# One level of Strassen's algorithm for five products of each layer of the first block

### What is the reference?

```python
proj = x @ w_in[l]                                        # x: 256 x 1024
q, k, v, cb, cc, cu, qm, gates = jnp.split(proj, IN_SPLITS, axis=-1)
...
y_attn = diff_attention(q, k, v, lam, lam_init, diff_subln_g[l])   # 256 x 1024
y_conv = short_gated_conv(cb, cc, cu, conv_w[l])                   # 256 x 512
y_mem = memory_attention(qm, mem, w_mem_kv[l])                     # 256 x 512
g = jax.nn.sigmoid(gates.reshape(B, S, N_BRANCH, D))
merged = (g[:, :, 0] * (y_attn @ w_br_attn[l])
          + g[:, :, 1] * (y_conv @ w_br_conv[l])
          + g[:, :, 2] * (y_mem @ w_br_mem[l]))
mix = merged @ w_out[l]
x = layer_norm(DEEPNORM_ALPHA * x + mix, ln1_g[l], ln1_b[l])
f = grouped_moe(x.reshape(B * S, D), ...)                 # 16 experts
x = layer_norm(DEEPNORM_ALPHA * x + f, ln2_g[l], ln2_b[l])
```

### Which lines change?

The five products are split in halves by tokens (two of 128), by the 1024 features summed over, and by the two weight tiles of 512 columns. Seven products of 128 tokens x 512 x 512 take the place of eight. VectorE makes four sums of blocks of the input (`row_sum`) and four sums of blocks of the weight tiles, in place in the ring (`tile_sum`), and combines the seven results (`unit`). The gates and the merged rows are held in token layout; the merged rows are transposed back for the output projection. ScalarE copies the first product out of its bank, and takes the sigmoid of the gates from SBUF. Two tiles are released together. In layer 1 the scaling of the context tokens is done one chunk at a time among the keys. The order in which tiles are loaded is not changed.

```diff
+            def unit(src, sums, summed=0, waits=(), between=None, last_but_one=None):
+
+                wa, wb = (slot(next_tile(), DC, 512) for half in range(2))
+                lo, hi, first, second = slice(0, KH), slice(KH, DC), slice(0, P), slice(P, T)
+                n = C.next("unit_read", 6) - 6
+
+                def product(b, rows, w):
+                    free(b)
+                    for k in range(KH):
+                        ins = mm(bank[b][:], rows[:, k, :], w[:, k, :], start=(k == 0), stop=(k == KH - 1))
+                    return ins
+
+                def tile_sum_ready():
+                    pe.wait_ge(s_tile_sums, C.next("tile_sums"))
+
+                def handed(ins, b, nth):
+                    ins.then_inc(s_full["dve"], 1)
+                    last[b] = (s_unit_read, n + nth)
+
+                product(0, src[:, lo, first], wa[:, lo, :]).then_inc(s_full["act"], 1)
+                last[0] = (s_first, C.next("first"))
+                handed(product(1, src[:, hi, first], wa[:, hi, :]), 1, 1)
+                if between:
+                    between()
+                if summed:
+                    pe.wait_ge(s_row_sums, summed)
+                handed(product(3, sums[:, 12:16, :], wb[:, hi, :]), 3, 4)
+                tile_sum_ready()
+                handed(product(5, sums[:, 0:4, :], wa[:, lo, :]), 5, 5)
+                tile_sum_ready()
+                handed(product(2, sums[:, 8:12, :], wb[:, lo, :]), 2, 3)
+                tile_sum_ready()
+                handed(product(6, sums[:, 4:8, :], wb[:, hi, :]), 6, 2)
+                if last_but_one:
+                    last_but_one()
+                tile_sum_ready()
+                handed(product(4, src[:, hi, second], wa[:, hi, :]), 4, 6)
+                used(2)
+
+            def token_blocks(src):
+
+                w = slot(next_tile(), CC, D)
+                for tc in range(TC):
+                    for half in range(2):
+                        b = ring_bank("dve")
+                        for k in range(CC):
+                            ins = mm(bank[b][:], src[:, k, tc * P:tc * P + P], w[:, k, 512 * half:512 * half + 512],
+                                     start=(k == 0), stop=(k == CC - 1))
+                        full(ins, b, "dve")
+                used()
+
+            def turned_merged(tc, half):
+
+                pe.wait_ge(s_merged, C.next("merged"))
+                transposes([merged[:, tc, (4 * half + j) * P:(4 * half + j + 1) * P] for j in range(4)],
+                           ring_bank("act"), "act")
+                return last[(turn["act"] - 1) % 2]
...
-                token_product(X)
-                token_product(X)
+                unit(X, x_sums1, summed=3 * l + 1)
                 tile_features(X, T, "act")
                 tile_features(X, T, "act")
                 tile_features(X, T, "dve")
-                tile_features(X, T, "act")
-                tile_features(X, T, "act")
+                unit(X, x_sums1)
                 release()
                 pe.wait_ge(s_conv, C.next("conv"))
-                tile_features(cbT, T, "dve", kc=CC, width=D)
+                token_blocks(cbT)
...
-                for t in range(2):
-                    w = slot(next_tile(), DC, 512)
-                    for c in range(4):
-                        feature_product(w, c, X, T, "act")
-                        if t + c == 0:
-                            for hp in range(HEADS // 2):
-                                norm_sums([view(2048 + 512 * hp, 512)], 512, mean_v, 4 + hp % 2, s_square)
-                    used()
-                wait_read("dve")
-                tile_features(ymT, T, "dve", kc=CC, width=D)
-                tile_features(X, T, "act")
-                tile_features(X, T, "act")
+
+                def head_sums():
+                    for hp in range(HEADS // 2):
+                        norm_sums([view(2048 + 512 * hp, 512)], 512, mean_v, 4 + hp % 2, s_square)
+
+                unit(X, x_sums2, summed=3 * l + 2, between=head_sums)
+                token_blocks(ymT)
+                unit(X, x_sums2)
                 release()
                 pe.wait_ge(s_attn_out, C.next("attn_out"))
-                tile_features(oT, T, "dve")
-                tile_features(oT, T, "dve")
-
+                turned = []
+                unit(oT, o_sums, summed=3 * l + 3, last_but_one=lambda: turned.append(turned_merged(0, 0)))
                 w = []
                 for tc in range(TC):
                     for t in range(2):
                         if tc == 0:
                             w.append(slot(next_tile(), DC, 512))
+                        if tc == 0 and t == 1:
+                            turned.append(turned_merged(1, 1))
+                            turned.append(turned_merged(1, 0))
                         b = ring_bank("dve")
                         for k in range(DC):
-                            if tc + t == 0:
-                                pe.wait_ge(s_merged, C.next("merged"))
+                            if tc + t == 0 and k == 0:
+                                pe.wait_ge(*turned[0])
+                            if tc + t == 0 and k == 2:
+                                turned.append(turned_merged(0, 1))
+                            if tc + t == 0 and k == 4:
+                                pe.wait_ge(*turned[1])
+                            if tc and t + k == 0:
...
+            def first_product():
+
+                act.wait_ge(s_full["act"], C.next("full_act"))
+                n = C.next("unit", 6)
+                if n > 6:
+                    act.wait_ge(s_unit_read, n - 10)
+                nc.scalar.copy(unit_first, bank[0][:]).then_inc(s_first, 1)
+
+            def branch_gates():
+
+                n = C.value("unit") - 6
+                for nth, tc, half in ((1, 0, 0), (4, 0, 1), (5, 1, 1), (6, 1, 0)):
+                    act.wait_ge(s_unit_read, n + nth)
+                    g = gates[:, tc, 512 * half:512 * half + 512]
+                    fn(g, g, ACT.Sigmoid).then_inc(s_branch_gate, 1)
...
-                for half in range(2):
-                    for tc in range(TC):
-                        copy_chunk(vtok[:, tc, 512 * half:512 * half + 512], 512)
+                first_product()
                 for dst in (cbT, ccT):
                     for c in range(CC):
                         copy_chunk(dst[:, c, :])
                 act.drain().then_inc(s_gate_copied, 1)
-                for c in range(DC):
-                    copy_chunk(gT[:, c, :], func=ACT.Sigmoid)
-                act.drain().then_inc(s_branch_gate, 1)
+                first_product()
+                branch_gates()
...
-                act.wait_ge(s_gates_used, C.next("gates_used"))
-                for c in range(DC):
-                    copy_chunk(gT[:, c, :], func=ACT.Sigmoid)
-                act.drain().then_inc(s_branch_gate, 1)
+                first_product()
                 for v, _ in heads:
                     root(v)
-                act.wait_ge(s_gates_used, C.next("gates_used"))
-                for c in range(DC):
-                    copy_chunk(gT[:, c, :], func=ACT.Sigmoid)
-                act.drain().then_inc(s_branch_gate, 1)
+                branch_gates()
+                first_product()
+                branch_gates()
+                first_product()
+                for tc, half in ((0, 0), (0, 1), (1, 1), (1, 0)):
+                    done(nc.scalar.copy(mergedT[:, 4 * half:4 * half + 4, tc * P:tc * P + P],
+                                        take()[:].rearrange("p (c t) -> p c t", c=4)))
...
+            def row_sum(src, sums, i):
+
+                lo, hi, first, second = slice(0, KH), slice(KH, DC), slice(0, P), slice(P, T)
+                part_ = lambda i: sums[:, 4 * i:4 * i + 4, :]
+                a, b, op = ((src[:, lo, second], src[:, hi, second], ALU.add), (part_(0), src[:, lo, first], ALU.subtract),
+                            (src[:, lo, first], src[:, lo, second], ALU.subtract),
+                            (src[:, hi, first], part_(1), ALU.subtract))[i]
+                drain()
+                tt(part_(i), a, b, op)
+                if i == 3:
+                    drain().then_inc(s_row_sums, 1)
+
+            def unit_tiles(sa):
+
+                return ring[:, sa, 0:2048], ring[:, sa, 2048:4096], ring[:, sa + 1, 0:2048], ring[:, sa + 1, 2048:4096]
+
+            def tile_sum(i, sa):
+
+                b11, b21, b12, b22 = unit_tiles(sa)
+                out_, a, b = ((b11, b12, b11), (b12, b22, b12), (b22, b22, b11), (b21, b22, b21))[i]
+                tt(out_, a, b, ALU.subtract)
+                drain().then_inc(s_tile_sums, 1)
+
+            def unit(sa, dst, each=None, more=(), filler=()):
+
+                def finished(ins, tc, half):
+                    ins.then_inc(s_unit_read, 1)
+                    if each:
+                        drain()
+                        each(tc, half, dst(tc, half))
+
```

(113 more changed lines are left out.)

### Where does the old version spend its time?

One profiled execution on the slowest core, in us unless ns is written; L12 is line 12 of the kernel. 1 busy time (PEld: TensorE's weight loads), 2 busy tenths in 40 slices (PEclk: granted clock), 3 DMA queues, 4 the chain that ended last, 5 costly groups with the idle time before them and its releaser, 6 DMA issues.

```text
span 2467.9 us, 26282 instructions
## 1 busy us (share of the span) xinstructions
PE 2327.7 (94%) x10943; PEld 1657.4 (67%) x10943; DVE 826.0 (33%) x1720; ACT 425.1 (17%) x958; POOL 3.5 (0%) x23
## 2 busy tenths in 40 slices
PE   5999899899989998998999897989999998989998
PEld 4687487544456874775444585548888886668887
DVE  3410632311144106233111338535455432841101
ACT  1010420211111104202111215320000002330000
POOL 0000000000000000000000000000000000000000
PEclk8999999899999999998999999999999999999998
DMA  7343943499963348433999610001212223214230
GB/s 299 136 169 138 375 171 137 193 419 428 427 270 137 136 169 358 189 136 142 420 428 427 267 69 35 1 0 69 103 69 81 94 115 156 84 39 164 107 117 18
DMA packets 35076, 449.95 MB, mean 182 GB/s; under 512 B 5144, under 2 KB 6026, under 8 KB 7306
## 3 DMA queue, kind: packets, MB, share of 16 engines
q1 hardware_dynamic: 32496, 447.63, 45.7%
q10 hardware_dynamic: 2458, 0.59, 0.2%
HBM read 447.15 MB, written 1.05 MB: 182 GB/s over the span
## 4 chain that ended last, share of the span: by engine, by line
PE 82%; DMA 7%; DVE 6%; ACT 1%; DVEq 1%; issue 1%; ACTq 0%; SPq 0%
PE banks L493 79%; DMA ring<-in_w_exp_up 7%; PE banks L1194 1%; DVE tiny L2275 1%; DVE arena L1660 1%; PE banks L592 1%; PE banks L910 0%; DVE arena L1649 0%; DVEq L1661 0%; DVE arena L2292 0%; DVE tiny L1843 0%; ACT arena L1495 0%; DVE arena L1857 0%; PE banks L825 0%; DVE banks L1840 0%
## 5 line engine op out<-in xcount | busy, mean ns | idle before, releaser
L493 PE MATMUL banks<-arena,ring 128*128 128x256 f32 (+1 forms) x2736 | 651.4, 398 | 17.1 <-ACT arena L1495 11.2
L493 PEld LDWEIGHTS banks<-arena,ring 128*128 128x128 f32 x2736 | 523.3, 192 | 138.0 <-issue 66.8
L493 PE MATMUL banks<-X,ring 128*128 128x256 f32 x1792 | 394.3, 382 | 14.7 <-DVEq L1789 11.5
L493 PE MATMUL banks<-ring,arena 128*64 128x512 f32 (+1 forms) x1664 | 391.1, 594 | 7.2 <-DMA ring<-in_w_exp_up 5.8
L493 PEld LDWEIGHTS banks<-X,ring 128*128 128x128 f32 x1792 | 343.6, 192 | 65.5 <-issue 14.4
L493 PEld LDWEIGHTS banks<-ring,arena 128*64 128x64 f32 (+1 forms) x1664 | 135.9, 141 | 246.3 <-issue 242.0
L493 PE MATMUL banks<-arena 128*128 128x128 f32 (+6 forms) x1616 | 256.7, 354 | 16.6 <-issue 6.0
L493 PEld LDWEIGHTS banks<-arena 128*128 128x128 f32 (+2 forms) x1616 | 168.0, 183 | 89.3 <-issue 40.5
L1308 ACT ACTIVATE arena<-banks 128x256 f32<-128x256 f32 (+1 forms) x132 | 56.9, 434 | 509.3 <-PE banks L493 501.5
L493 PE MATMUL banks<-arena,wsums 128*128 128x256 f32 x528 | 118.9, 379 | 0.0
L493 PE MATMUL banks<-ring 128*128 128x256 f32 x528 | 118.5, 379 | 0.0
(11 more groups left out here) (285 smaller groups left out, 1618.1 us busy)
## 6 DMA issues: line engine op xcount, KB each, us to landing
ring<-in_w_in SPq DMA_DIRECT2D x38, 2048.0 KB, 9.7
ring<-in_w_exp_gate SPq DMA_DIRECT2D x32, 2048.0 KB, 13.5
ring<-in_w_exp_up SPq DMA_DIRECT2D x32, 2048.0 KB, 16.6
ring<-in_w_exp_down SPq DMA_DIRECT2D x32, 2048.0 KB, 12.3
ring<-in_w_ada SPq DMA_DIRECT2D x24, 2048.0 KB, 9.4
ring<-in_w_ffn SPq DMA_DIRECT2D x22, 2048.0 KB, 8.3
ring<-in_w_down SPq DMA_DIRECT2D x16, 1408.0 KB, 6.1
ring<-in_w_out SPq DMA_DIRECT2D x8, 2048.0 KB, 10.7
```

The costliest lines, as they stand in the source:

```text
L493: ins = nc.tensor.matmul(out, weights, moving, start=start, stop=stop)
```

### What were the times without the change?

| | |
|---|---|
| time, median of 3 (lowest to highest) | 2461.7 us (2458.34 to 2465.77) |
| the profiled execution: time, span | 2469.59 us, 2467.9 us |
| TensorE matmul busy | 2327.7 us (94%) |
| TensorE weight load busy | 1657.4 us (67%) |
| VectorE busy | 826.0 us (33%) |
| ScalarE busy | 425.1 us (17%) |
| mean granted clock of TensorE | 0.973 |
| read from HBM | 447.15 MB, 182 GB/s over the span |
| chain that ended last, by engine | PE 82%, DMA 7%, DVE 6% |

### Did it help?

The edit saved 1.5% of the run time.

The changed kernel took 2425.32 us (median of 4, 2420.37 to 2430.73) against 2460.12 us for the kernel before (median of 4, the first three runs and one more beside it): 34.8 us faster. The ratio of the two, 0.9848 with a 95% interval of 0.9832 to 0.9865, comes to 37 us (33 to 41 us). The profiled execution of the changed kernel took 2420.37 us, that of the kernel before 2469.59 us. That last one is longer than all four runs of the kernel before. So the two traces differ by 49 us and overstate the gain; comparing stretch by stretch shows which part belongs to the change.

What follows compares the result with a forecast made beforehand. It took TensorE to bound the kernel where the change acts. Matmuls -36, spreading -3, transposes +6 and new waits +4 summed to -29 us, giving 2433 us, 8 times in 10 between 2421 and 2447 us.

Steps and rivals of the forecast that it cites:

- TensorE bounds the stretches, so what it no longer does is taken from the end, 36 us: Gates and branches: TensorE sets the time, VectorE is busy for a small part; fewer matmuls save 36 us.
- 38 or 35 us: Matmul saving over both layers: 38 us, or 35 us if the mean of the 256-column rows holds some lost clock.
- Transposes of merged rows, 6 us in all: Turning merged rows back adds 16 transposes a layer, twice the 1.54 us of eight: 6 us in all.
- Spreading the context scaling, 3 us: Layer 1: VectorE scales the context in one lump of 1.75 + 2.77 us; spreading gives back about 3 us.
- New waits, 4 us in all: Crowded VectorE work in three units and the last unit's finish chain: 2 us of waits a layer, 4 in all.
- The finish chain into the output projection: The last unit's finish chain feeds the output projection; counted within the 2 us of new waits a layer.
- The experts keep their length: Experts' stretch behind, bound by loads of about 21 us waited for in each pair, keeps its length.
- The way to the other side: Late tile sums, 4 us in each of ten units, clock drops, 6 us of transposes: 2472 us; slower given 0.04.

### Why was the prediction right, and where its terms were off?

The main cause of the 34.8 us is the missing eighth of the matmuls in ten products of 256x1024x1024. With the same layout, the same transposes and the same spread context scaling, but eight products of half blocks instead of seven in each, and so without any sums on VectorE, the kernel was only 2.8 us faster than the kernel before beside it: 32 us of the 34.8 us were gone. By the ratios, 0.9986 instead of 0.9848, it is 0.0138 x 2465 = 34 us, and by the traces 33.5 us in the stretches that the change touches. The matmuls that came back are 40, of two instructions at 0.429 us: 34.3 us.

- *TensorE bounds the stretches, so what it no longer does is taken from the end, 36 us.* Right. In the stretch of gates, branches and output projection of layer 0, which holds three of the ten products, TensorE was busy 122.77 of 123.03 us before, and is busy 113.89 of 115.35 us after. The working gave 38 or 35 us, and the sum took 36 us without a reason for that value; it was a good one. At the full clock a product took 27.6 us in feature layout and 27.47 us in token layout, and takes 24.03 us now: 3.6 us less for eight of them and 3.4 us less for the two of the values, 35.6 us. The 38 us came from a mean over 256-column matmuls that held some at a lower clock, as the prediction suspected.
- *Transposes of merged rows, 6 us in all.* Too large: 1.75 us a layer, 3.5 us in all. The row of 1.54 us for eight that it was taken from stands in the router, at a granted clock of 0.60 while those eight ran; between matmuls at the full clock eight took 0.87 us.
- *Spreading the context scaling, 3 us.* Too small: with it put back as one lump, the stretch ahead of attention in layer 1 was 4.4 us longer; spread in the kernel before and nothing else changed, that stretch was 4.0 us shorter, and the whole kernel 4 to 12 us faster. The wait itself was sized well, 3.23 us with 0.52 us left of it. The missing piece was the clock, granted at 0.92 for the 22.5 us behind the wait, 1.7 us.
- *New waits, 4 us in all.* Mis-sized upwards. With the tile sums left out, the stretch of gates, branches and output projection is 1.32 and 1.17 us shorter in the two layers, 2.5 us together, and the one ahead of attention in layer 0 is not shorter at all. Three of the seven products run before the first tile sum is wanted, where the prediction counted two, and the sums start after the first of them. The longest new wait is 0.93 us for a bank behind the memory gate, where two reciprocals of 3.35 us stand between the sums and the combining. The finish chain into the output projection, named as a risk, cost nothing: transposes and matmuls follow each other without idle time.
- *The experts keep their length.* Their main part did, 215.50 us before and 216.21 us after in layer 0, bound by loads in both. Their end was 3.3 and 3.5 us shorter in the two profiled executions, which the last section takes up.

Summed with the measured terms, -35.6 - 4.4 + 3.5 + 2.5 = -34.0 us, where -29 us was predicted. The three smaller terms erred to the same side, by 2.5, 1.4 and 1.5 us, and this is what put the prediction too high. In the traces the touched stretches are 35.2 us shorter. Of the 1.2 us left, 1.1 us lie in the first query matmuls of the two layers, which the change leaves as they were: 57.56 us before and 56.93 us after for the first 256 instructions of layer 0, 15.30 and 14.82 us for the first 64 of layer 1, the latter at a granted clock of 0.93 and 0.96.

The way to the other side, late tile sums in every unit to 2472 us, did not come. Its sum also leaves out the 3 us of the spreading; with them it comes to 2469 us.

### What carries over to other kernels?

In this kernel TensorE was busy 98% to 99.8% of the stretches and VectorE a quarter to three tenths of them, and there a level of Strassen's algorithm paid nearly its whole eighth. The first three products of each unit need no tile sum, and the sums are made in place while products run. Ten units took 33.5 us out of the traces, where the missing instructions are 34.3 us, with 92 us of tile sums beside them; the transposes that the token layout needs took 3.5 us back. Price added small instructions, such as transposes, from a row at the clock they will run at. Price a TensorE wait of some microseconds with the lower clock behind it: here a wait of 3.23 us lost 1.7 us more.

### What did the runs show of the hardware?

Behind the experts of a layer the program has a conditional part for further rounds (`pe.If(more >= 1)`), and TensorE's first matmul behind it starts after an idle time that differs between programs and layers. In the kernel before, of layer 0:

```profile
697.30 5.56 PE L493 MATMUL banks<-arena 128*128 128x256 f32 x10 [2.95 <-issue]
```

and in the changed kernel:

```profile
677.26 3.01 PE L500 MATMUL banks<-arena 128*128 128x256 f32 x8 [0.73 <-ACT arena L1463]
```

It was 2.95 and 2.08 us in the two layers of the kernel before, and 2.34 and 2.29 us with the context scaling spread there. It was 0.73 us in both layers of the changed kernel, also with the scaling put back as a lump and with the tile sums left out, and 0.73 and 2.58 us with eight products in place of seven. The work there is the same in all six. The Trainium skill, page "Runtime: NRT & Kernel Launch", section "Instruction fetch mechanics", says that a taken branch to a target outside the two pages held forces a fetch before execution goes on. By that rule, where the code happens to lie would decide, and the pattern of 0.73 or over 2 us fits it; no run here moved the code alone, so it stays an explanation that is not shown. The shorter idle time is 3.6 us of the difference between the two profiled spans; whether the other executions have it too is not known.

Weight loads were not a limit. They fell from 97.08 to 51.48 us in the stretch of gates, branches and output projection of layer 0, with token layout and fewer matmuls. With eight products in token layout they were 56.21 us, and the stretch, 124.66 us, was no shorter than the 123.03 us before.
